# Eight-core encoder layer: 11 constant loads moved from SyncE's queue to ScalarE's, with a 16 KB bias round trip, column pieces and x blocks loaded in slot order

## What was changed

- The 11 transfers leave SP's queue. ScalarE issues them on its own queue, behind blocks k = 5 (`cos`, `sin`), 6 (gains), 7 (`h`), 9 (`sinks`, `valid`) and 11 (the rest).
- x block 0 and u0 come in four alternating column pieces, each with its own semaphore. x blocks 1, 2 and 3 are asked for ahead of u1, after u5 and after u10.
- `bias_rows` is stored once (16 KB) by SP after u7, and read back by SP after u9. In the reading the queries of the window heads stand in reversed order. A matmul with a permutation (`turn`, made by VectorE) takes the place of the transposes of q and of the window probabilities, and turns them there and back.
- The matmul for the bias moves behind `keys_values(1)`, VectorE's addition behind block 3, and TensorE's wait for it behind `keys_values(3)`.
- Slots 12 to 17 come free one by one as u20 to u23 are used, where before no unit under u24 was allowed there; slots 18 and 19 come free after u32 instead of u36.

```diff
-ATTENTION_DONE = U_OUT + 12
+ATTENTION_DONE = U_OUT + 8
-    last = {n: -2 for n in NEAR} | {n: U_OUT - 1 for n in LATE} | {n: ATTENTION_DONE for n in LAST}
+    last = {n: -2 for n in NEAR} | {n: U_KVB + min(n - LATE[0], 3) for n in LATE} | {n: ATTENTION_DONE for n in LAST}
-        allowed = [n for n in last if n in NEAR or u >= U_OUT]
-        n = min(allowed, key=lambda n: (last[n], n))
+        n = min((n for n in last if last[n] < u), key=lambda n: (last[n], n))
...
+            def store_bias():
+                sp.wait_ge(bias_sum, 1)
+                sp.dma_start(bias_scratch, bias_rows[:, :]).then_inc(bias_out, 16)
+            def load_bias():
+                sp.wait_ge(bias_out, 16)
+                for s in range(2):
+                    skewed = bass.AP(tensor=bias_scratch.tensor, offset=s * PITCH + REL0 - OWN0 - (TOK - 1),
+                                     ap=[[1, TOK], [2 * PITCH, HEADS // 2], [1, BAND]])
+                    sp.dma_start(bias[rows(s), :, :], skewed).then_inc(bias_in, 16)
...
-            pool.dma_start(bias_scratch.rearrange("h (r l) -> h r l", l=PITCH)[:, 0:TOK, :],
-                           bias_rows[:, :].unsqueeze(1).to_broadcast([HEADS, TOK, PITCH])).then_inc(bias_out, 16)
...
             for k in range(KT):
-                if k == 0:
+                keys_values(k)
+                if k == 1:
+                    pe.wait_ge(consts_in["bias_parts"], 48)
+                    pe.matmul(bank[0:HEADS, B_Q[0], :], table[:, :], onehot[:, :], start=True, stop=True).then_inc(bias_mm, 1)
+                if k == GROUPS - 1:
                     pe.wait_ge(bias_sum, 1)
-                keys_values(k)
...
-                        last = pe.transpose(bank[:, B_Q[half], n * P:(n + 1) * P], q_tok[:, head * HD:(head + 1) * HD], ident[:, :])
+                        last = pe.matmul(bank[:, B_Q[half], n * P:(n + 1) * P], q_tok[:, head * HD:(head + 1) * HD], turn[:, 0:2, :],
+                                         start=True, stop=True)
...
                 halves_of(k)
+                if k == 5:
+                    act.dma_start(cos[:, :, :], c_cos.rearrange("(t p) c -> p t c", p=P)).then_inc(consts_in["rope"], 16)
+                    act.dma_start(sin[:, :, :], c_sin.rearrange("(t p) c -> p t c", p=P)).then_inc(consts_in["rope"], 16)
```

## The program it belongs to

```python
u = rmsnorm(h, attn_norm_g[i]); proj = u @ w_in[i]          # q, k, v of two groups of heads
oa = global_axial_attention(...)                            # normalised q/k, rotary cos and sin
ob = window_sink_attention(...)                             # |i-j| <= 128, bias by relative distance
h = h + concat([oa, ob]) @ w_out[i]
h = h + square(relu(rmsnorm(h) @ w_up[i])) @ w_down[i]
e = rmsnorm(p[i] @ ple_w[i]); gate = sigmoid(rmsnorm(h) @ w_gate[i])
h = h + gate * e                                            # then a final rmsnorm
```

## The kernel as it stood

| | us |
|---|---|
| median of 3 runs (669.9 to 670.54) | 670.01 |
| the profiled execution | 666.03 |
| its span, slowest core (core 5) | 664.2 |
| spans of the 8 cores | 651.6 to 664.2 |
| TensorE busy in the span | 477.6 (72%) |
| chain that ended last, share of transfers | 60% |

### Profiler output for the unedited kernel

How to read it: one execution, slowest core, us unless ns; L and a number is a source line. 1 busy time by engine, 2 the same in 40 slices (tenths; PEclk the granted TensorE clock), 3 DMA queues, 4 the chain that set the end, 5 groups by cost and what they waited for, 6 DMA issues and landing times.

```text
span 664.2 us, 4858 instructions; the slowest of 8 cores (651.6 to 664.2 us)
## 1 busy us (share of the span) xinstructions
PE 477.6 (72%) x1998; PEld 192.2 (29%) x1998; DVE 97.4 (15%) x172; ACT 86.9 (13%) x208; POOL 19.2 (3%) x26
## 2 busy tenths in 40 slices
PE   5925899989999996566666666567666666666663
PEld 2604476558643322121111111111111112112111
DVE  2303542775330000000000000000000000001002
ACT  2301343556240001000001000001000001001002
POOL 0003200200000000000000000000000000000001
PEclk8976898889999987999999999999999999999997
DMA  8969999951499999999999999999999999999991
GB/s 243 337 137 299 354 345 346 314 175 64 151 315 344 346 351 320 331 350 348 346 335 337 343 345 343 345 334 342 347 343 337 335 343 343 346 336 337 338 324 48
DMA packets 33302, 204.58 MB, mean 308 GB/s; under 512 B 4312, under 2 KB 5944, under 8 KB 9600
## 3 DMA queue, kind: packets, MB, share of 16 engines
q1 hardware_dynamic: 32368, 202.17, 89.8%
q0 software_dynamic: 752, 1.84, 1.5%
q10 hardware_dynamic: 160, 0.26, 0.1%
HBM read 202.68 MB, written 1.57 MB: 308 GB/s over the span
## 4 chain that ended last, share of the span: by engine, by line
DMA 60%; PE 16%; DVE 1%; ACT 1%; issue 0%; POOL 0%; SPq 0%; POOLq 0%; DVEq 0%; ACTq 0%
DMA raw<-in_weights 41%; DMA raw_late<-in_weights 15%; PE bank L404 9%; DMA raw_last<-in_weights 5%; PE bank L424 1%; PE bank L427 1%; PE bank L430 1%; PE bank L517 1%; PE bank L502 1%; PE bank L508 1%; ACT junk L665 0%; POOL q_rstd L389 0%; DVE h L1006 0%; DVE gate L1004 0%; DVE kb_tok L954 0%
## 5 line engine op out<-in xcount | busy, mean ns | idle before, releaser
L404 PE MATMUL bank<-raw,act_b 128*64 128x512 f32 x416 | 100.3, 607 | 41.9 <-DMA raw<-in_weights 41.4
L404 PE MATMUL bank<-raw,act_a 128*64 128x512 f32 x376 | 91.6, 619 | 37.4 <-DMA raw<-in_weights 37.2
L404 PE MATMUL bank<-raw_late,act_a 128*64 128x512 f32 x200 | 48.5, 608 | 26.0 <-DMA raw_late<-in_weights 25.8
L404 PE MATMUL bank<-raw_late,act_b 128*64 128x512 f32 x176 | 44.6, 637 | 20.7 <-DMA raw_late<-in_weights 20.5
L404 PEld LDWEIGHTS bank<-raw,act_b 128*64 128x64 f32 x416 | 26.5, 137 | 109.3 <-DMA raw<-in_weights 56.5
L404 PEld LDWEIGHTS bank<-raw,act_a 128*64 128x64 f32 x376 | 24.4, 139 | 102.6 <-DMA raw<-in_weights 65.2
L424 PE MATMUL bank<-w_hi,x_hi 128*128 128x512 f32 x112 | 36.7, 448 | 19.1 <-ACT w_hi L631 15.5
L989 DVE TENSOR_SCALAR y<-bank,rstd 128x512 f32<-128x512 f32 x4 | 3.0, 751 | 287.6 <-PE bank L404 287.6
L765 ACT ACTIVATE y<-bank,rstd 128x512 f32<-128x512 f32 x4 | 2.8, 688 | 323.2 <-PE bank L404 323.2
L427 PE MATMUL bank<-w_lo,x_hi 128*128 128x512 f32 x112 | 34.6, 430 | 2.1 <-DVE w_lo L807 2.1
L404 PE MATMUL bank<-raw,xt 128*64 128x512 f32 x128 | 32.2, 656 | 4.2 <-DMA raw<-in_weights 4.2
(11 more groups left out here) (134 smaller groups left out, 246.4 us busy)
## 6 DMA issues: line engine op xcount, KB each, us to landing
raw<-in_weights SPq DMA_DIRECT2D x123, 1024.0 KB, 32.6
raw_late<-in_weights SPq DMA_DIRECT2D x48, 1024.0 KB, 33.4
raw_last<-in_weights SPq DMA_DIRECT2D x14, 1024.0 KB, 33.2
raw<-in_x SPq DMA_DIRECT2D x4, 1024.0 KB, 12.7
bias_scratch<-bias_rows POOLq DMA_DIRECT2D x1, 1024.0 KB, 25.5
raw<-in_weights SPq DMA_DIRECT2D x4, 256.0 KB, 26.9
bias<-bias_scratch POOLq DMA_DIRECT2D x2, 384.0 KB, 11.9
h<-in_x SPq DMA_DIRECT2D x2, 256.0 KB, 10.4
```

What stands on the lines that cost most here:

```text
L404: last = pe.matmul(bank[rows(b // 2), banks[b % 2], :], act, raw_of(u)[:, cols(b)], start=start, stop=stop)
```

## A guess before measuring

Bound by the weight stream, 3.10 us per MB: 101.5 + 49.5 + 1.0 + 6.9 + 458.4 + 14.2 = 631.4 us of span against 664.2, median forecast 637 us, range 629 to 657 (about 0.8).

## On the chip

Change in run time: -3.8%.

| | before | after |
|---|---|---|
| median, same chip (us) | 670.27 (669.9 to 670.64) | 644.74 (641.25 to 647.55, 4 runs) |
| the profiled execution | 666.03 | 643.39 |
| its span, slowest core | 664.2 (core 5) | 641.6 (core 0) |
| T on that core | 125.96 | 109.54 |
| phase B on that core | 49.46 | 54.50 |

The ratio is 0.9618 [0.9554, 0.9682]: 25.5 us faster, where 33 were forecast. 644.74 lies inside the range, 7.7 us above the number. All medians and ratios of this document leave out executions in which the cores of one die or of both ran some per cent slower, at a lower clock.

The account below looks back on a forecast made before the run.

Parts of the forecast that it names:

- T: End of phase A, the work ahead of TensorE's attention steps; forecast at 101.5 us instead of 125.96.
- phase B: From T to u23's use, TensorE on u20 to u23 under attention steps; 49.5 us plus 1.0 for turned matmuls.
- the entry: After phase B, the first unit asked for lands and the stream is full; taken as 6.9 us.
- the tail: What lies behind the full weight stream at the kernel's end; taken as 14.2 us.
- the hole: Stretch 28.78 to 56.81 us at 210 GB/s; TensorE loses 19.15 us, mostly waiting for u5, asked late behind the constants.
- The rival built on it: Moving the constants saves nothing and their delay eats all: 670 us, no change; chance 0.02.
- The small rows: x block 0 in pieces with 512-byte rows instead of 2 KB; between nothing and 4 us, 0.5 taken.
- u10: Weight unit in phase A, forecast to land at 57.2 us where TensorE wants it at about 55.7; 1.3 us.
- the first rival: The hole moves: constants occupy the engines, u10 late instead of u5, about 10 us more of T; 645 to 665; chance 0.24.
- GpSimd's tables: GpSimd's table work now falls among phase A's busy blocks and may hold up VectorE; 0 to 5.2 us, 1.7 taken.
- Its signs of being wrong: Many-microsecond issues on ScalarE, a wait for `h` at block 13, SP idle at `bias_out` with stream dry, phase B over 51 us.
- three units: At u23's use, units up to u37 asked for instead of u34, so fewer remain behind the entry; 9.3 us saved.

Follow-up runs that it names:

- only the move: The kernel before with only the 11 constants moved from SP's to ScalarE's queue, the 1 MB store kept; 670.8 us, ratio 0.9998.

## Review

### Why the prediction was right in part

The sum, step by step on core 0. T came 8.0 us later than forecast (109.54 for 101.5), phase B 4.0 longer (54.50 for 50.5), the entry 0.3 and the tail 2.4 us shorter (6.57 and 11.80), and the stream behind the entry 0.8 longer (459.2 for 458.4). That is 10.1 of the 10.2 us by which the span missed. The median stood 1.4 us above the profiled execution instead of 4.0, which takes 2.6 back. T's 8.0 us are four differences: block 4 began 4.4 us later than forecast, blocks 4 to 7 took 3.3 less (13.33 for 16.6: GpSimd did nothing there, and TensorE never waited), from there to block 8 it took 5.9 more, and from block 8 to T 1.0 more.

That the time lies in the range owes something to luck. The largest term of the sum, 24.5 us from T, was tied to the constants' move; about 15 came on the mean of the cores, and the runs tie them to the bias's way, for which the sum has no term.

- **The cause of the hole: half right.** That u5 was asked late is true, and asking it early closes the hole (only the move: 315 GB/s). But the step "24.5 us from T" by way of the constants fails. The move alone is worth 0.9998, since the constants, landing late, bring GpSimd's order into the path, where it was not before; and undoing it in the changed kernel costs nothing that can be measured. In this change T's gain hangs on the bias's way. It takes the store out of the hole, shortens SP's standstill (34.7 to 24.2 us) and takes the reading out of GpSimd's queue. The prediction prices it at nothing ("so this costs nothing").
- **The rule.** Moving the constants to another queue saved nothing in the end. The Trainium skill (DMA: Bandwidth & Descriptors, Issuing engines are not separate DMA queues) says that transfers from any engine share the same DMA engines; the two runs agree, 0.9642 on SP and 0.9618 or 0.966 on ScalarE. The rival built on it, no change at all, was still wrong, since the rest of the change is worth 20 us and more.
- **The small rows: mis-sized.** 0.5 us was taken, "near nothing", from a range up to 4. The first 2 MB landed 4.2 us later on core 0 than on core 5 before, 2.8 later on the means, and u5, predicted at 31.3, at 35.60 (34.6 on the mean). x's rows account for 1.0 of the 2.8. The rest, beside u0 in pieces of 2 KB rows, has no term in the sum.
- **u10: mis-sized.** 1.3 us were taken; TensorE waited 5.63 (7.6 on the mean of the cores), and u10 landed at 63.18 for 57.2. Two things made it late: the late start, and the bias's reading, which is worth 6.8 us at block 8 (64.6 to 57.8) and not 2.3. This is the first rival's place, "u10 comes late instead of u5", with a price of 4.9 to 10.1 us over the cores where it said about 10. Its cause was another, though: with the reading in phase B the wait is 1.7 us at most, and `cos`, `sin`, the gains and `h` are still asked for ahead of u10's use.
- **The turned matmuls: sized right, at a like clock.** 1.0 us was taken; it is 1.0 at the upper level of the clock (2.02 for 1.06) and 1.8 at the lower (3.75 for 1.94). The Trainium skill (Perfetto Trace Analysis, Transposes) advises a transpose in place of a standard matmul for such work; the rows agree at both levels. What the sum did not have is core 0's lower clock in phase B, 0.83 against 0.95: TensorE was busy for 52.03 us there, against 46.18. The mean of the cores was 51.7 for 49.2.
- **GpSimd's tables: over-priced.** 1.7 us were taken. From block 8 to T went 45.57 us, for 44.5 forecast with that term in it. But TensorE was busy in all of the 45.57, so no wait for the tables shows; the granted clock was 0.84, and 0.90 in the 42.83 us that the same work took before (83.13 to 125.96).
- **Its signs of being wrong.** One came: a phase B longer than 51 us. The full stream began at 170.61 us for 159, and the last landing was at 629.8 for 617.
- **Right:** block 0 earlier, by 4.2 us for 5.3 (10.07 for 14.24, on the mean 10.7 for 14.9); no issue stuck on ScalarE, and no wait for `h`; the store's landing hidden behind u8 and u9 (45.40 us for "about 42"); three units (9 to 11 us for 9.3); 3.10 us per MB (459.2 / 148).

### What to carry to other kernels

A hole can come from a late request and a slow transfer together, so that taking away either one closes it, and the second edit then adds nothing: before pricing an edit at the whole hole, ask what else closes it, and which engine's program order the freed time passes through next. Where the transfers' share is already 1, look at the GB/s: the small rows here cost time at both places tried in phase A, and they belong in a stretch with room. A change that gains 25 us may have parts that are worth nothing, and only runs with one part alone show which. Before comparing two rows of one engine, look at the clock of each: 3.75 and 1.06 us were 2.02 and 1.06.

### What the runs showed that was not expected

- Issues can stand still while the stream does not: without the store SP was held for 12.48 and 13.01 us in the issue of one 64 KB gain, 15.32 before; in the second of these kernels the stream ran at a share of 1.01 and 330 GB/s meanwhile (14 to 28 us), and at 1.01 and 249 GB/s from 28 to 45.
- SP's standstill depends on what else moves: the same 11 constants held it for 34.7 us beside the 1 MB store and for 24.2 without it (33 to 35 and 22.6 to 24.2 over the cores).
- The 64 KB gains asked on ScalarE's queue beside the full weight stream landed 19 to 38 us after their issue, on the cores shown; `p_tok`, of the same size, between 8.3 and 33.0.
- 0.75 MB read in skewed rows of 1.5 KB delayed the stream behind it by about 7 us. Whether that is the length of the rows, their place in memory or the 64 partitions of each half was not separated.
